# Expert biases as three-row matmuls on 32-partition strips

## The diff under test

The bias parts are still made by GpSimd, in memory that is lent and later taken over by `bias_use`. They are then stored to device memory as `bias_rows`, one block for each turn, and six small DMAs for each expert bring that expert's rows back: three partitions at each of the bases 0, 32, 64 and 96. The bias matmul multiplies these three rows by three rows of ones. Up's two halves stand on strips 0 and 1; the next gate's two halves and this down's two halves stand on strips 0 to 3, their four matmuls directly behind one another and ahead of the gate's first half. GpSimd's selector copies go, and its small `pace` operations get a semaphore of their own.

```diff
+        bias_rows = nc.dram_tensor("bias_rows", (NE + 1, 6, 3, COLS), BF16).ap()
...
-        bias_parts = sb("bias_parts", [3 * NE, 3 * D], BF16)
-        part_of = sb("part_of", [3 * NE, NE + 1], BF16)
-        bias_row = sb("bias_row", [3 * NE, 2, CAP], BF16)
+        bias_parts = lent("bias_parts", [3 * NE, 3 * D], BF16)
+        bias_use = sb("bias_use", [P, 3 * D], BF16)[:, 0:2 * D].rearrange("p (b s n) -> p b s n", b=2, s=2)
...
+        def bias_strip(g, q, kind):
+
+            return bias_use[32 * g:32 * g + 3, q, kind, :]
...
+            sp.wait_ge(parts_set, 1)
+            for q in range(3):
+                own = bias_parts[q * NE:(q + 1) * NE, :].rearrange("e (k h n) -> e k h n", k=3, h=2)
+                sp.dma_start(bias_rows[0:NE, 0:2, q, :], own[:, 0, :, :]).then_inc(bias_stored, 16)
+                sp.dma_start(bias_rows[NE:NE + 1, 0:2, q, :], own[0:1, 0, :, :]).then_inc(bias_stored, 16)
+                sp.dma_start(bias_rows[1:NE + 1, 2:4, q, :], own[:, 2, :, :]).then_inc(bias_stored, 16)
+                sp.dma_start(bias_rows[1:NE + 1, 4:6, q, :], own[:, 1, :, :]).then_inc(bias_stored, 16)
             sp.wait_ge(mixed, NT)
             load(0, DOWN_1)
-
+            sp.wait_ge(bias_stored, 16 * 12)
+
+            bias_at = sp.alloc_register("bias_start")
+            TURN = 6 * 3 * COLS
+
+            def load_bias(at, q):
+
+                flat = bias_rows.rearrange("t g i n -> (t g i n)")[bass.ds(at, TURN)].rearrange(
+                    "(g i n) -> g i n", g=6, i=3)
+                for g in range(2):
+                    sp.dma_start(bias_strip(g, q, 1), flat[4 + g]).then_inc(up_in[q], 16)
+                for g in range(4):
+                    sp.dma_start(bias_strip(g, q, 0), flat[g]).then_inc(gate_down_in[q], 16)
+
+            def load_first_bias():
+                for g in range(2):
+                    sp.dma_start(bias_strip(g, 1, 0), bias_rows[0, g]).then_inc(gate_down_in[1], 16)
+                load_bias(TURN, 0)
+
+            def load_bias_at(e, q):
+
+                sp.reg_mul(bias_at, e, TURN)
+                load_bias(sp.snap(bias_at, min_val=0, max_val=(NE - 2) * TURN) + 2 * TURN, q)
+
+            load_first_bias()
             sp.wait_ge(rounds_set, 1)
             rounds = sp.value_load(rounds_i[0:1, 0:1], min_val=1, max_val=ROUNDS)
             with sp.Fori(0, rounds) as r:
                 for u in (GATE_0, GATE_1):
                     sp.wait_ge(unit_done, r * PER_ROUND + (u + 1))
                     load(D * D, u)
-                with sp.Fori(0, NE - 2) as e:
-                    for pos, (u, ahead) in enumerate(((UP_0, 1), (UP_1, 1), (GATE_0, 2), (DOWN_0, 1), (DOWN_1, 1),
-                                                      (GATE_1, 2))):
-                        sp.wait_ge(unit_done, turn(r, e, pos) + 1)
-                        load_at(e + ahead, u)
+                with sp.Fori(0, NE // 2 - 1) as two:
+                    for i in range(2):
+                        e = two * 2 + i
+                        for pos, (u, ahead) in enumerate(((UP_0, 1), (UP_1, 1), (GATE_0, 2), (DOWN_0, 1), (DOWN_1, 1),
+                                                          (GATE_1, 2))):
+                            sp.wait_ge(unit_done, turn(r, e, pos) + 1)
+                            load_at(e + ahead, u)
+                            if pos == 0:
+                                load_bias_at(e, (i + 1) % 2)
 
                 for pos, u in enumerate((UP_0, UP_1, GATE_0, DOWN_0, DOWN_1, GATE_1)):
                     sp.wait_ge(unit_done, turn(r, NE - 2, pos) + 1)
...
-            def stage_bias(e, j):
-                g.tensor_copy(bias_row[:, j % 2, :], part_of[:, bass.ds(e, 1)].to_broadcast([3 * NE, CAP])
-                              ).then_inc(bias_set, 1)
...
-            def bias(q, kind, first_bank):
-                for h in range(2):
-                    c = kind * D + h * COLS
-                    mm(bank[first_bank + h][0:CAP, :], bias_row[:, q, :], bias_parts[:, c:c + COLS], start=True, stop=False)
+            def bias(q, kind, strips, first_bank):
+
+                for h, g in enumerate(strips):
+                    rows = slice(32 * g, 32 * g + 3)
+                    mm(bank[first_bank + h][0:CAP, :], ones[rows, 0:CAP], bias_use[rows, q, kind, :], start=True,
+                       stop=False)
 
             def unit(u, S, buffer, parts, first_bank, pieces=(0, 1)):
 
@@ -1187,9 +1224,9 @@
                 pe.wait_ge(place_set, r * NEP + 1)
                 find(r * NEP + 1)
                 x_transpose(0, r * per_round, r * NEP + 2)
-                pe.wait_ge(bias_set, r * (NE + 1) + 1)
+                pe.wait_ge(gate_down_in[1], r * (32 * NE + 32) + 32)
                 pe.wait_ge(xl_set, r * (2 * (NE + 1)) + 2)
-                bias(0, 0, 0)
+                bias(1, 0, (0, 1), 0)
                 unit(GATE_0, r * PER_ROUND, 1, x_parts[0], 0)
                 unit(GATE_1, r * PER_ROUND + 1, 2, x_parts[0], 0)
                 with pe.Fori(0, BODIES) as b:
@@ -1208,23 +1245,25 @@
                             i.then_inc(act_T, 1)
 
                         x_transpose(j + 1, r * per_round + b * 2 + (j + 1) // 2, I)
-                        bias(j % 2, 1, 2)
+                        pe.wait_ge(up_in[j % 2], r * (16 * NE) + b * (16 * UNROLL) + (32 * (j // 2) + 32))
+                        bias(j % 2, 1, (0, 1), 2)
                         unit(UP_0, T, 0, own, 2)
                         pe.wait_ge(y_scaled, A * 2 + 2)
                         find(I)
                         unit(UP_1, T + 1, 1, own, 2)
 
                         pe.wait_ge(glu_set, A * 2 + 2)
-                        pe.wait_ge(bias_set, X + 2)
                         pe.wait_ge(xl_set, X * 2 + 4)
-                        bias((j + 1) % 2, 0, 0)
+                        pe.wait_ge(place_set, I + 1)
+                        pe.wait_ge(gate_down_in[j % 2], r * (32 * NE + 32 * (j % 2)) + b * (32 * UNROLL)
+                                   + (64 * (j // 2) + 64 + 32 * (j % 2)))
+                        bias(j % 2, 0, (0, 1), 0)
+                        bias(j % 2, 0, (2, 3), 4)
                         unit(GATE_0, T + 2, 2, other, 0, (0,))
                         act_transpose(0)
                         unit(GATE_0, T + 2, 2, other, 0, (1,))
                         act_transpose(1)
 
-                        pe.wait_ge(place_set, I + 1)
-                        bias(j % 2, 2, 4)
                         pe.wait_ge(act_low_set, A * 2 + 1)
                         unit(DOWN_0, T + 3, 0, (act_high, act_low), 4)
                         pe.wait_ge(act_low_set, A * 2 + 2)
```

More of the change, by code:

```diff
@@ L182, in build @@
         unseen = sb("unseen", [P, 2, KEYS], BF16)
-        pace = sb("pace", [1, 2 * UNROLL + 3])
+        pace = sb("pace", [1, 2 * UNROLL + 2])
         spare_act = sb("spare_act", [P, 1])
@@ L266, in build @@
         gathered = [sem(f"gathered{i}") for i in range(2)]
-        x_T, xh_set, xl_set, bias_set = sem("x_T"), sem("xh_set"), sem("xl_set"), sem("bias_set")
+        x_T, xh_set, xl_set, bias_stored = sem("x_T"), sem("xh_set"), sem("xl_set"), sem("bias_stored")
+        gate_down_in = [sem(f"gate_down_in{i}") for i in range(2)]
+        up_in = [sem(f"up_in{i}") for i in range(2)]
         high_set, low_set, high_used, unit_done = (
@@ L271, in build @@
         act_T, act_high_set, act_low_set = sem("act_T"), sem("act_high_set"), sem("act_low_set")
-        y_scaled = sem("y_scaled")
+        y_scaled, paced = sem("y_scaled"), sem("paced")
         g_ffn_in, h_rows_set = sem("g_ffn_in"), sem("h_rows_set")
@@ L369, in _ @@
                     load(0 if u in (GATE_0, GATE_1) else (NE - 1) * D * D, u)
+                    if pos == 0:
+                        load_bias(NE * TURN, 1)
                 with sp.If(r + 1 < rounds):
                     sp.wait_ge(unit_done, (r + 1) * PER_ROUND)
+                    load_first_bias()
                     for u in range(UNITS):
@@ L415, in _ @@
             g.memset(ranks[:], -FAR)
-            g.memset(part_of[:], 0.0)
             g.iota(minus_from[:], pattern=[[NE, 2]], base=-2 * NE, channel_multiplier=1,
@@ L427, in _ @@
             g.tensor_scalar(minus_from[:], minus_from[:], 0.0, -1.0, ALU.is_ge, ALU.mult).then_inc(bias_step, 1)
[L428 to L431, removed]
             pool.wait_ge(bias_in, 16 * 9)
             g.tensor_scalar(bias_raw[:, D:2 * D], bias_raw[:, D:2 * D], 1.0, None, ALU.add).then_inc(bias_step, 1)
-            pool.wait_ge(bias_step, 5)
+            pool.wait_ge(bias_step, 2)
             for i in range(2):
                 g.tensor_copy(bias_parts[:], bias_raw).then_inc(bias_step, 1)
-                pool.wait_ge(bias_step, 6 + 3 * i)
+                pool.wait_ge(bias_step, 3 + 3 * i)
                 g.tensor_scalar(bias_parts[:], bias_parts[:], minus_from[:, 1 - i:2 - i], None, ALU.mult
                                 ).then_inc(bias_step, 1)
-                pool.wait_ge(bias_step, 7 + 3 * i)
```

(27 more changed lines are left out.)

## What the kernel has to compute

```python
def expert_block(args):                      # x: tokens of expert e, w_*[e]: 1024 x 1024
    toks, e = args
    xb = h_pad[toks]
    gate = jnp.minimum(xb @ w_gate[e] + b_gate[e], SWIGLU_LIMIT)
    up = jnp.clip(xb @ w_up[e] + b_up[e], -SWIGLU_LIMIT, SWIGLU_LIMIT)
    glu = gate * jax.nn.sigmoid(SWIGLU_ALPHA * gate)
    return ((up + 1.0) * glu) @ w_down[e] + b_down[e]
```

## Baseline

| | |
|---|---|
| time, median of 3 runs | 1418.68 us (1416.64 to 1419.08) |
| the profiled execution | 1418.45 us, span 1416.7 us |
| PE matmul, busy | 1362.3 us, 96% of the span |
| VectorE, busy | 1161.4 us, 82% |
| ScalarE, busy | 897.7 us, 63% |
| GpSimd, busy | 313.8 us, 22% |
| chain that ended last | PE 94%, DMA 3% |
| bias matmuls, line 1157 | 194 of 382 ns each, 58.4 us busy |
| GpSimd's selector copy, line 467 | 33 of 1921 ns each, 63.4 us busy |
| mean granted TensorE clock | 0.976 of full speed |

### Profiler output for the unedited kernel

How to read it: one execution, slowest core, us unless ns; L and a number is a source line. 1 busy time by engine, 2 the same in 40 slices (tenths; PEclk the granted TensorE clock), 3 DMA queues, 4 the chain that set the end, 5 groups by cost and what they waited for, 6 DMA issues and landing times.

```text
span 1416.7 us, 18286 instructions
## 1 busy us (share of the span) xinstructions
PE 1362.3 (96%) x6513; PEld 901.1 (64%) x6513; DVE 1161.4 (82%) x1112; ACT 897.7 (63%) x816; POOL 313.8 (22%) x201
## 2 busy tenths in 40 slices
PE   6999995999999999999999999999999999999995
PEld 5887444666666666666666666666666666666663
DVE  5766127788888888888888888888888888888885
ACT  4133104577777777777777777777777777777774
POOL 2900001122212221222122212221222122212220
PEclk9899995999999999999999999999999999999998
DMA  8002814999999999999999999999999999999984
GB/s 266 1 1 88 342 39 158 343 370 370 367 370 370 370 371 371 372 370 370 371 367 368 370 364 372 368 363 376 367 373 370 371 366 368 375 368 371 369 290 140
DMA packets 119713, 451.84 MB, mean 319 GB/s; under 512 B 6077, under 2 KB 7770, under 8 KB 119690
## 3 DMA queue, kind: packets, MB, share of 16 engines
q1 hardware_dynamic: 109738, 423.72, 79.6%
q0 software_dynamic: 6464, 21.96, 6.4%
q10 hardware_dynamic: 3488, 5.85, 1.3%
HBM read 434.41 MB, written 17.10 MB: 319 GB/s over the span
## 4 chain that ended last, share of the span: by engine, by line
PE 94%; DMA 3%; DVE 1%; ACT 1%; issue 1%; SPq 0%; ACTq 0%; POOL 0%; POOLq 0%; DVEq 0%
PE bank L1170 50%; PE bank L1176 25%; PE bank L1098 4%; PE bank L972 3%; PE bank L1157 3%; PE bank L999 3%; PE bank L992 3%; DMA ring<-in_w_in 1%; DMA wout<-in_w_out 1%; PE bank L1038 1%; PE bank L1046 0%; PE bank L1037 0%; PE bank L1047 0%; DMA sums<-y_both,to_row 0%; ACT high_of L567 0%
## 5 line engine op out<-in xcount | busy, mean ns | idle before, releaser
L789 DVE TENSOR_TENSOR ring_low<-ring,high_of 128x2048 fp32r<-128x2048 f32 x388 | 870.5, 2292 | 106.2 <-ACT high_of L567 106.2
L567 ACT ACTIVATE high_of<-ring 128x2048 fp32r<-128x2048 f32 x388 | 713.2, 1911 | 0.0
L1170 PE MATMUL bank<-high_of,x_split 128*80 128x512 f32 x2080 | 537.8, 400 | 0.0
L1170 PEld LDWEIGHTS bank<-high_of,x_split 128*80 128x80 f32 x2080 | 303.9, 149 | 161.7 <-issue 1.5
L1176 PE MATMUL bank<-ring_low,x_split 128*80 128x512 f32 x1040 | 283.3, 394 | 0.0
L455 POOL TENSOR_TENSOR pace<-steps 1x1 f32<-1x1 f32 x67 | 78.4, 1170 | 879.8 <-ACT y_both L635 569.8
L1170 PE MATMUL bank<-high_of,act_split 128*80 128x512 f32 x1024 | 262.7, 398 | 0.0
L1176 PEld LDWEIGHTS bank<-ring_low,x_split 128*80 128x80 f32 x1040 | 153.8, 148 | 87.0 <-issue 0.4
L1170 PEld LDWEIGHTS bank<-high_of,act_split 128*80 128x80 f32 x1024 | 151.4, 148 | 84.7
L635 ACT ACTIVATE y_both<-bank,gate_c 80x512 f32<-80x512 f32 x64 | 40.3, 680 | 213.1 <-PE bank L1176 213.1
L1176 PE MATMUL bank<-ring_low,act_split 128*80 128x512 f32 x512 | 139.2, 394 | 0.0
(11 more groups left out here) (187 smaller groups left out, 840.4 us busy)
## 6 DMA issues: line engine op xcount, KB each, us to landing
ring<-in_w_gate SPq DMA_DIRECT2D x66, 2048.0 KB, 9.3
ring<-in_w_up SPq DMA_DIRECT2D x64, 2048.0 KB, 9.3
ring<-in_w_down SPq DMA_DIRECT2D x64, 2048.0 KB, 8.7
ring<-in_w_in SPq DMA_DIRECT2D x2, 2048.0 KB, 16.8
wout<-in_w_out SPq DMA_DIRECT2D x2, 2048.0 KB, 13.7
hx<-in_x SPq DMA_DIRECT2D x4, 512.0 KB, 4.4
sums<-hx ACTq DMA_DIRECT2D x1, 2048.0 KB, 8.8
normed_rows<-work ACTq DMA_DIRECT2D x1, 2048.0 KB, 11.9
```

The lines of the kernel that those rows point to most:

```text
L567: s.activation(half_unit(high_of[buffer], p), half_unit(ring[ring_of[u]], p), ACT.Copy).then_inc(high_set, 1)
L789: v.tensor_tensor(half_unit(ring_low[at], p), half_unit(ring[at], p), half_unit(high_of[buffer], p), ALU.subtract).then_inc(low_set, 1)
L1170: mm(bank[first_bank + h][0:CAP, :], x[:, k0 + k, :], wh[:, k, h * COLS:(h + 1) * COLS], start=False, stop=False)
```

## Timing with the edit

Faster: a run takes 0.78% less time than it did.

The kernel after takes 1407.78 us (median of 4 runs, 1407.62 to 1408.04) against 1418.22 us for the kernel before beside it: a ratio of 0.9922, interval 0.991 to 0.9934.

What follows compares the result with a forecast made beforehand. TensorE's matmuls were taken to bound the expert loop; 1.32 - 0.5 - 0.5 gave about 0.3 us an expert, 10 us over 32 experts, so 1408 us was expected, with 1397 to 1419 as the range.

Steps and rivals of the forecast that it cites:

- What bounds the loop: In the expert loop TensorE's matmuls fill all 35.50 us of an expert; VectorE works 32.88 us, GpSimd's 7.86 us are off the path.
- The old price: Six bias matmuls of an expert lie on TensorE's path: a pair costs 0.44 us, three pairs 1.32 us.
- The overlap: Bias matmuls on different strips can overlap, as two attention-score heads at the change of halves take 0.67 us together.
- The change of shape: Switching the array's shape around the bias groups, four times an expert, costs 0.1 to 0.15 us a change.
- The sum: Gain per expert in the loop: 1.32 - 0.5 - 0.5 = about 0.3 us, 10 us over 32 experts.
- the two streams: Four gate and down bias matmuls stream as one, up's two as one; together about 0.5 us an expert.
- the four changes: Four changes of the array's shape around the bias groups cost 0.5 us an expert.
- The other side: Strips don't overlap, or each shape change drains a 0.38 us matmul: 0.2 us more an expert, about 1425 us; slower 0.10.
- its first condition: The bias matmuls' strips don't overlap; one of two conditions given for about 1425 us.
- The offsets between matmuls of a group: Within a bias group on strips, some 0.03 us on top of its stream of about 0.22 us.

## Review

### Why the prediction was right

The forecast was 1408 us, the measured median is 1407.78 us. Point by point, and the main cause with it:

- **What bounds the loop.** The forecast held TensorE to be the limit, VectorE close behind it, and GpSimd off the path. With GpSimd's copies put back into the changed kernel an expert took the same 35.53 us, and the kernel 1409.59 us, whose ratio to the kernel before, 0.9931, overlaps that of the change, 0.9922. So the removed selector copies (63.4 us of GpSimd) gave nothing. The 35.50 us that the forecast took for an expert of the kernel before was the width of the stretch it had read; an expert measures 35.84 us, which changes nothing in its sum.
- **The old price.** A pair of bias matmuls was taken at 0.44 us and three pairs at 1.32 us. The stretch that lost down's pair became 0.43 us shorter, from 17.33 to 16.90 us.
- **The overlap.** The forecast took it from the attention scores, where two heads on different halves of the array overlapped. It holds for strips of 32: four bias matmuls last 0.41 us together, as long as two. With all of them on one strip, and nothing else changed, the kernel took 1436.05 us, 1.1% over the kernel before. By the Trainium skill's page TensorE: Matmul & The Clock Gate, section Measured speedup vs the span model, a packed group lasts one matmul and about 4 ns for each further tile. The trace agrees: 0.41 us for the group of four, 0.405 us for one.
- **The change of shape.** The forecast took 0.1 to 0.15 us for each of four changes an expert, from one such change in the scores. Without any bias matmul the stretch with both groups fell from 15.61 to 14.61 us, so 0.50 us a group; with a stream of about 0.21 us taken off (0.83 us came back for four streams on one strip), 0.29 us are left for two changes, 0.15 us each, the upper end. The trace shows how: after the change to strips the first weight load starts together with its matmul, where in the kernel before it came 0.23 us ahead. The Trainium skill's page TensorEngine Tiling (Array Packing), section Key Properties, says that a change of tiling mode drains the engine. The trace agrees: nothing is loaded ahead across the change.
- **The sum, and the main cause.** The forecast was 1.32 - 0.5 - 0.5 = about 0.3 us an expert. It measured 0.30 us (35.83 against 35.53), and the loop became 9.5 us shorter. Two of its terms missed in opposite ways and cancelled: the two streams were put at 0.5 us and measured about 0.42, the four changes were put at 0.5 us and measured about 0.58. The cause is narrower than "three-row matmuls are cheaper". On strips a group costs 0.50 us whether it holds two or four matmuls, and an old pair cost 0.43 us. Up's pair by itself lost 0.08 us, and the gate's too: together the stretch with both grew from 15.46 to 15.61 us. The gain is that down's pair rides in the gate's group for nothing: the stretch that it left became 0.43 us shorter, against the 0.15 us that the other two pairs lost. With down's pair on strips but back at its old place the kernel took 1424.55 us, 0.35% slower than the kernel before (0.22 to 0.47%).
- **The other side.** Slower was to come if strips did not overlap, or if each change of shape drained a whole matmul. Neither happened. The forecast put that side at about 1425 us, from 0.2 us more an expert; with the overlap taken away the loop really took 27.1 us more than in the changed kernel, and the kernel 1436.05 us, so that figure was too low for its first condition.
- **What was mis-sized.** The offsets between matmuls of a group were put at some 0.03 us; they are 0.01 us or less, as the group of four lasts 0.41 us and one matmul 0.405. The forecast also didn't split the gain between pairs, and so didn't say that the strip shape alone, without the joining, loses.
- **What it didn't contain.** In the profiled runs the loop began 0.7 us earlier (first bias matmul at 239.01, not 239.76), and the first twelve weight matmuls took 4.20 us, not 4.77. The changed kernel and the two in which only strips or the place of down's pair were edited have the same code up to the first bias matmul, and came to it at 239.01, 240.08 and 239.46 us, with the 239.76 of the kernel before between them; the last of them took 4.40 us for the twelve, with the same code as the changed kernel there. So this part is taken as chance; it was not tested. These 1.3 us stand beside the loop's 9.5 us, so that the forecast came within 0.3 us of the measured time is partly luck.

### What to carry to other kernels

Matmuls with few rows can run side by side on strips of 32 partitions, but every stay in that shape costs its two changes (0.29 us here) beside one stream (0.21 us). Against full-array matmuls of 0.215 us two on strips lose and four win, so first look for matmuls that can be moved next to each other, and only then change their shape. When the limiting engine gets shorter, look at how early the next one delivers, in the worst turn of the loop and not in the mean: here VectorE's activation was ready 1.05 us ahead in three experts of four but 0.24 us in the fourth, and a kernel without bias matmuls kept only about 24 (its loop's gain) of the 32 us that their removal was worth.

### What was not expected of the hardware

- The price of a group on strips did not depend on its content: 0.50 us for down's pair alone on strips at its old place (17.40 against 16.90 us without it), and the group at the gate gave nothing back when it went from four to two (15.61 and 15.60 us).
- A wait can come once in four experts. Without bias matmuls the stretch was 14.61 us three times and 15.41 us the fourth time, seven times over, which is where 5.6 us of the missing 8 went; the 0.08 us lost between the activation's transposes in each expert give the rest, 2.6 us. The trace shows ScalarE loading a table for 1.28 us at the head of each loop body of four experts: its rounding starts 1.5 us later there, VectorE's subtraction with it, and 0.8 us of that reach TensorE.
- GpSimd's copies do slow VectorE's subtractions a little, 2285 to 2291 ns, as the pair of kernels with and without them shows. The copies in turn last longer beside VectorE: with them put back, the six in the loop that no subtraction overlapped took 0.74 us each, and the 25 beside two subtractions 2.35 to 2.48 us.
